# Differential attention: where the copy and the output stand in a step of ScalarE

### What does this kernel compute?

```python
def block(args):
    qb, j = args
    qpos = j * Q_BLOCK + jnp.arange(Q_BLOCK)
    dist = jnp.abs(qpos[:, None] - kpos[None]).astype(F32)
    s = jnp.einsum('bqhd,bkhd->bhqk', qb, k).astype(F32) * scale - slopes[:, None, None] * dist
    p = jax.nn.softmax(s, axis=-1).reshape(B, H, 2, Q_BLOCK, S)
    a = p[:, :, 0] - lam_full * p[:, :, 1]
    return jnp.einsum('bhqk,bkhe->bqhe', a.astype(v.dtype), v)

o = lax.map(block, (qb_all, jnp.arange(nb)))
o = o.transpose(1, 0, 2, 3, 4).reshape(B, S, H, 2 * d)
o = rmsnorm(o, subln) * (1.0 - lam_init)
```

### What was edited?

ScalarE's instructions are the same. In a step it did the exponentials of u, the output of u-2 and the copy of u-1. Now it does the exponentials of u, the copy of u-2 and the output of u-3, and the loop has one step more. The slot of `at0` is the same for each block as before. No other engine's program is changed.

```diff
--- before.py
+++ after.py
@@ -1297,15 +1297,14 @@
                     values(i, 1)
                     act.wait_ge(v_turned, i + 1)
                     nc.scalar.activation(m.a(v0, S), m.bank(6, S), ACT.Copy).then_inc(v_ok, 1)
-                    for u in range(1, NB + 2):
+                    for u in range(1, NB + 3):
                         if u < NB:
                             exps(i, u)
-                        if u >= 2:
-                            output(i, u - 2)
-                        if u <= NB:
-                            act.wait_ge(a_turned, 8 * i + u)
-                            nc.scalar.activation(m.a(at0 + ((u - 1) % 2) * S, S), m.bank(4, S),
-                                                 ACT.Copy).then_inc(at_ok, 1)
+                        if 2 <= u < NB + 2:
+                            act.wait_ge(a_turned, 8 * i + u - 1)
+                            nc.scalar.activation(m.a(at0 + (u % 2) * S, S), m.bank(4, S), ACT.Copy).then_inc(at_ok, 1)
+                        if u >= 3:
+                            output(i, u - 3)
                     act.wait_ge(var_ok, i + 1)
                     nc.scalar.activation(m.a(ST0 + 24, NB), m.a(ST0 + 24, NB), ACT.Sqrt).then_inc(rooted, 1)
```

### Where does the old version spend its time?

One profiled execution on the slowest core, in us unless ns is written; L12 is line 12 of the kernel. 1 busy time (PEld: TensorE's weight loads), 2 busy tenths in 40 slices (PEclk: granted clock), 3 DMA queues, 4 the chain that ended last, 5 costly groups with the idle time before them and its releaser, 6 DMA issues. The chain is left out here.

```text
span 3309.1 us, 30083 instructions
## 1 busy us (share of the span) xinstructions
PE 2924.6 (88%) x10816; PEld 1541.5 (47%) x10816; DVE 871.2 (26%) x1739; ACT 709.3 (21%) x1346; POOL 199.1 (6%) x256
## 2 busy tenths in 40 slices
PE   6989998989798894999999689998998859999994
PEld 4845554555445543444444345445455334444441
DVE  4433344555512124000000216244111330000003
ACT  2134444010002220111111214233122201111112
POOL 0030000000000002000000200000000020000001
PEclk9989999999899996999999889999999969999997
DMA  5280110111311014999999910012010169999996
GB/s 155 83 346 24 35 48 20 45 51 39 123 37 57 8 60 149 368 406 410 401 408 405 329 55 15 1 39 58 0 64 9 54 235 364 407 403 409 407 403 270
DMA packets 166389, 595.45 MB, mean 180 GB/s; under 512 B 41592, under 2 KB 103928, under 8 KB 139290
## 3 DMA queue, kind: packets, MB, share of 16 engines
q1 hardware_dynamic: 132218, 484.02, 38.7%
q0 software_dynamic: 22640, 75.03, 6.0%
q10 hardware_dynamic: 11440, 35.20, 2.7%
HBM read 523.36 MB, written 70.84 MB: 180 GB/s over the span
## 5 line engine op out<-in xcount | busy, mean ns | idle before, releaser
L2231 PE MATMUL psum<-sbuf 128*128 128x512 f32 x1024 | 452.6, 600 | 2.8 <-ACT sbuf L2323 2.2
L222 PE MATMUL psum<-sbuf 128*128 128x512 f32 x768 | 336.3, 600 | 11.3 <-PEq L153 11.3
L2231 PEld LDWEIGHTS psum<-sbuf 128*128 128x128 f32 x1024 | 193.8, 192 | 238.3 <-issue 233.4
L222 PEld LDWEIGHTS psum<-sbuf 128*128 128x128 f32 x768 | 147.1, 192 | 196.6 <-issue 196.6
L2273 PE MATMUL psum<-sbuf 128*128 128x512 f32 x512 | 227.7, 598 | 0.0
L2243 PE MATMUL psum<-sbuf 128*64 128x512 f32 x512 | 226.6, 595 | 0.6 <-ACT sbuf L2323 0.6
L2245 PE MATMUL psum<-sbuf 128*64 128x512 f32 x512 | 226.6, 595 | 0.0
L2389 DVE TENSOR_TENSOR sbuf<-sbuf,psum 128x512 f32<-128x512 f32 x32 | 22.0, 688 | 693.1 <-PE psum L2231 693.1
L1478 PE MATMUL psum<-sbuf 128*128 128x512 f32 x384 | 170.5, 605 | 8.7 <-issue 8.7
L843 PE MATMUL psum<-sbuf 128*128 128x512 f32 x384 | 170.6, 604 | 6.9 <-DVE sbuf L1062 3.7
L1179 PE MATMUL psum<-sbuf 128*128 128x512 f32 x384 | 170.0, 602 | 6.0 <-PEq L153 6.0
(11 more groups left out here) (312 smaller groups left out, 3559.7 us busy)
## 6 DMA issues: line engine op xcount, KB each, us to landing
sbuf<-in_f_w_gate SPq DMA_DIRECT2D x64, 2048.0 KB, 15.8
sbuf<-in_f_w_up SPq DMA_DIRECT2D x64, 2048.0 KB, 19.3
sbuf<-in_f_w_down SPq DMA_DIRECT2D x64, 2048.0 KB, 17.5
y_slots<-sbuf POOLq DMA_DIRECT2D x47, 512.0 KB, 19.3
y_slots<-sbuf ACTq DMA_DIRECT2D x32, 512.0 KB, 11.6
sbuf<-in_e_w_in SPq DMA_DIRECT2D x24, 512.0 KB, 3.8
sbuf<-in_x SPq DMA_DIRECT2D x2, 4096.0 KB, 15.4
spectra<-sbuf ACTq DMA_DIRECT2D x8, 1024.0 KB, 3.8
```

The source lines that it names most:

```text
L222: t = nc.tensor.matmul(m.bank(2 * (blk % 4) + h), m.a(MT0 + c * S + blk * P, P), m.a(ww[c] + h * BANK, BANK), start=(c == 0), stop=(c == n ...
L2231: x = nc.tensor.matmul(m.bank(b), m.a(xt0 + c * P, P), m.a(wat[0][t] + c * EH, EH), start=(c == 0), stop=(c == KC - 1))
```

### How fast was the old version?

| quantity | value |
|---|---|
| time, median of 3 runs | 3314.4 us (3308.97 to 3317.74) |
| the profiled execution's own time | 3310.67 us |
| its span | 3309.1 us |
| TensorE matmuls busy | 2924.6 us (88%) |
| VectorE busy | 871.2 us (26%) |
| ScalarE busy | 709.3 us (21%) |
| mean granted TensorE clock | 0.942 of full speed |
| 199 to 545 us (about this stage): TensorE, VectorE, ScalarE busy | 314.5, 152.9, 157.2 of 346 us |

### What was expected?

It took each 4.97 us step as set by TensorE's scores, VectorE's two maxima and the next scores, not ScalarE. Two-step loop 1.8 us plus tail 3.3 us, times 4 pairs, gave 3314.4 + 20.5 = 3335 us, range 3325 to 3343.

### Faster or slower?

New time over old: 1.0074, so slower.

| quantity | before | after |
|---|---|---|
| time, median (5 runs each) | 3310.39 us | 3335.37 us |
| ratio, 95% interval | | 1.0074 (1.0062 to 1.0086) |
| span of the profiled execution | 3309.1 us | 3331.1 us |
| TensorE, VectorE, ScalarE busy | 2924.6, 871.2, 709.3 us | 2925.9, 871.5, 709.3 us |

The changed kernel is 25.0 us slower, with the same work on every engine.

The account below looks back on a forecast made before the run.

Parts of the forecast that it names:

- ScalarE did not pace a step: Head-pair steps: ScalarE works about 4 of 4.97 us, its waits of 0.82 and 0.16 us are slack; nothing to win.
- The strongest case for the other side: Head pairs: if ScalarE's waits paced the step, removing 0.98 us in seven steps gives about 3287 us; chance of faster 0.03.
- the loop of two steps: Third to eighth block's scores in each pair: 10.85 us where 9.94 was enough, adding about 1.8 us.
- The tail: Last scores to last product of each pair: serialises, about 17.35 us after 14.03, so 3.3 us more.
- The sum: Over the four head pairs: (1.8 + 3.3) x 4 = 20.5 us added.
- nothing later takes it back: Head-pair stage: TensorE's order is serial, so the 20.5 us stay in the total time.

### Why was the prediction right, and where a term was missing?

**ScalarE did not pace a step, so reordering it could gain nothing.** Borne out. A step of 4.97 us was set by TensorE's scores, VectorE's two maxima and the next scores. These lines of the kernel before show that loop (L1353 is VectorE's biased maximum, L1194 the scores with their weight load, PEld); the scores that it starts from stand at 240.21:

```profile
242.47 1.22 DVE L1353 CUSTOM_DVE_ANT_0 sbuf<-sbuf,psum 128x1024 f32<-128x1024 f32 x1 [0.42 <-PE psum L1194]
...
243.90 1.22 DVE L1353 CUSTOM_DVE_ANT_0 sbuf<-sbuf,psum 128x1024 f32<-128x1024 f32 x1
...
245.18 0.30 PEld L1194 LDWEIGHTS psum<-sbuf 64*128 64x128 f32 x4 [0.36 <-DVE sbuf L1353]
```

VectorE waits for the scores, and the weight load of the next scores, 4.97 us later, waits for VectorE. The waits of 0.82 and 0.16 us that ScalarE had in a step were slack. No pair became shorter. The strongest case for the other side was about 3287 us by removing these waits. It is refuted by the time, and by the kernel with a second bank and only the output a step late: there the wait of 0.82 us ahead of the output is gone, and the step is still 4.98 us.

**Main cause: the late copy and the late output both gate the value product on TensorE.** TensorE's program has scores, value product and transposes in a fixed order. In step u, where ScalarE has the exponentials of block u, TensorE's product of block u-2 reads the copy of u-2, and it may not write bank 6 of PSUM before the output of u-3 has read it. The change put both behind the exponentials of u, where before they stood ahead of them. Predicted: product 8.0 us behind the scores of u, the loop of two steps 10.85 us in place of 9.94. Measured at the full clock: 7.99 and 10.81 us. From block 2's scores to block 7's that is 26.49 us against 24.77, so 1.7 us where 1.8 was forecast. TensorE's waits ahead of the value products rose from 13.4 to 35.2 us.

**The tail.** When the scores run out, copy, output, product and transposes follow one another with nothing between them. The prediction let them add up there: 17.35 us from the last scores to the last product. Measured 17.41 us, before 14.03. At the full clock the tail is two thirds of the loss (3.4 of 5.1 us a pair).

**The size of the order's cost.** A pair that ran at the full clock throughout took 45.57 and 45.60 us before. It took 50.80 us changed, and 50.84 us when the changed kernel was profiled again. That is 5.2 us a pair where 5.1 was forecast, about 21 us for four.

**Which of the two.** The parts do not add up; each was tested against the other. With a second bank for odd blocks, so that the output gates nothing, the changed kernel's ratio to the kernel before fell from 1.0074 to 1.0039, and its extra waits from 21.6 to 7.4 us. With the second bank and the copy back in its place it was 1.0004 (0.9996 to 1.0013), the time of the kernel before. With the copy put back and one bank it was 1.0223: the copy of u-1 then waits for transposes behind the late product, and the next exponentials wait behind the copy, a ring of 6.97 us a step through both engines. So of the extra waits two thirds hang on the output through bank 6, and the last third on the late copy. In time the second bank took back only about half, as TensorE was busy 6.6 us longer in the pairs of that profile than before the change. And the output's delay, harmless with a second bank, is worst where the copy stands in its old place and the bank is shared. The section "Optimizing Tensor Performance", Matmuls, of the Trainium skill's page "Perfetto Trace Analysis" advises that independent matmul groups rotate through different PSUM banks, so that emptying one overlaps the next group. These runs agree where the output is late: with the second bank TensorE's waits in the pairs fell from 50.8 to 36.6 us, and with the copy in its old place from 79.0 to 29.0 us.

**The missing term: TensorE's clock.** The sum was 5.1 us for each of four pairs, 20.5 us, and held TensorE's durations constant. The medians differ by 25.0 us, and by 21.0 us when the changed kernel was timed a second time; the two agree within their intervals, so the times alone do not size this term. In the first profile TensorE's waits explain 21.6 us of the pairs' 25.66, and 4.0 us are the same matmuls taking longer. In the second, 19.7 us are waits and 0.8 us longer matmuls. Part of that is no effect of the change: scores early in a pair ran slowly in two pairs of the kernel before and in three of the changed one, behind waits for VectorE that are the same in both. The time of 3335.37 us met the forecast of 3335 us partly by chance: the forecast started from a median of 3314.4 us for the kernel before, and the five runs gave 3310.39. The statement that nothing later takes it back held inside the stage: from one pair's last product to the next pair's second scores it was 44.2 to 44.3 us before and after. The span grew by 22.0 us and the pairs by 25.66; the stretch ahead of the first pair was 1.9 us shorter and that behind the last 1.8 us, and TensorE was busy 2.7 us less outside the pairs. In the second profile the span grew by 20.8 us and the pairs by 20.6, so that part varies from run to run.

### What carries over to other kernels?

Ask of each instruction that moves later in an engine's program which in-order instruction on another engine waits for it, as an operand or as the reader that frees its buffer, and what stands behind that one; a wait that disappears on the moved engine is no gain if a loop through other engines sets the step. When one engine's order delays two things, test them crosswise: undoing one alone, the copy, took this kernel from 1.0074 to 1.0223 of the original's time, as the output still held the shared bank. Read the steady step and the drain at the end of a short loop apart; with eight blocks in a pair the drain cost twice as much as the steps.

### What did the runs show of the hardware?

In the four head pairs TensorE ran at the lower of its two clock levels in a few short stretches, each behind a wait. Where the clock fell, these rows of the changed kernel's first pair show it, from the timeline:

```profile
228.44 1.99 PE L1194 MATMUL psum<-sbuf 64*128 64x512 f32 x8 [1.86 <-DVE sbuf L1352]
...
233.32 3.68 PE L1194 MATMUL psum<-sbuf 64*128 64x512 f32 x8 [1.73 <-DVE sbuf L1352]
...
264.80 3.35 PE L1212 MATMUL psum<-sbuf 128*128 128x128 f32 x16 [3.00 <-ACT sbuf L1289]
```

and these are windows over the two slow ones (stretch, its length, busy time of TensorE's matmuls, its weight loads, VectorE, ScalarE and GpSimd, granted clock as a share of 2.4 GHz, DMA share, GB/s):

```profile
233.32:236.93 3.61, 3.61 (x9) 1.08 (x9) 1.76 (x4) 2.15 (x3) 0.00 (x0) 0.53 1.05 408
264.80:267.99 3.19, 3.19 (x17) 3.19 (x18) 1.61 (x3) 0.00 (x0) 0.00 (x0) 0.56 0.00 0
```

The scores took 3.68 us in place of 1.99 after waits of 1.86 and 1.73 us, and a tail product 3.35 in place of 2.02 us after a wait of 3.00 us, at a granted clock of 0.53 and 0.56, that is nearly all at 1.2 GHz. In the second profile of the same kernel the first pair had the same two waits (1.87 and 1.73 us), and its scores took 1.99 us. With the copy put back and one bank, where TensorE waits most, a tail product took 3.75 us after a wait of 4.07 us, the granted clock over the four pairs was 0.87 to 0.92, and 19.7 us of its loss were longer matmuls, as against 49.9 us of waits. A slow tail went with the length of its first wait, but not surely. Where that wait was 1.11 us (the kernel before, and the one with two banks and the copy put back) none of eight tails was slow. Where it was 1.99 to 3.00 us (the changed kernel twice, and with two banks) four of twelve were, two of four in one profile of the changed kernel and none in the other. Where it was 4.06 or 4.07 us all four were. Over whole pairs more waiting did not mean more slow time except at the largest: 36.6 us of waits stood with 161.95 us busy, 48.9 us with 156.15, and 79.0 us with 175.01. The section "What's actually happening" of the Trainium skill's page "TensorE: Matmul & The Clock Gate" says that activity is what releases the throttle, and that how many matmuls run slowly at the start of one kernel varies between its runs. These rows agree with the first in that each slow stretch stood behind a wait. The start of the kernel was not looked at, but the two profiles of the changed kernel differ in the same way: five slow stretches in the four pairs of one, three in the other.
